# A hybrid decoder layer: top-k rounds spread by a flatter table, two late groups of stick weights copied ahead of a split, a helper's start moved

### Which function is being tuned?

```python
def stick_breaking_attention(q, k, v):                # group A, 8 heads x 128
    z = einsum('bthd,bshd->bhts', qi, k) * scale
    log_beta = where(mask, log_sigmoid(z), -inf)
    log_1m_beta = where(mask, log_sigmoid(-z), 0.0)
    tail = cumsum(log_1m_beta, reverse=True) - log_1m_beta
    w = exp(log_beta + tail)
    return einsum('bhts,bshd->bthd', w, v)

def dsa_sparse_attention(q, k, v, q_idx, k_idx, w_idx):    # group B
    ...
    _, sel = lax.top_k(score, 256)                    # per query, over causal keys
    ...
```

### What was edited?

Five edits. `LATE_ROUNDS` spreads the 28 rounds over turns 1 to 14 with one 3 and one 1 (before: four turns of 3, two of 1, and none left for turn 14). ACT copies the high halves of both `BARE` groups ahead of `split_x(1)`, DVE the low halves of both ahead of `split_chunk(1)`. PE transposes group 10 between key blocks 3 and 4 of `half_sums(0, 1)` and only group 11 after it. POOL begins with chunk 0 when `split_chunk(1)` is done and no longer when all 12 groups are transposed.

```diff
-LATE_ROUNDS = [0, 2, 3, 2, 3, 2, 2, 3, 1, 2, 3, 2, 1, 2, 2, 0]
+LATE_ROUNDS = [0, 2, 2, 3, 2, 2, 2, 2, 1, 2, 2, 2, 2, 2, 2, 0]
...
     def gpsimd(self, pool):
-        pool.wait_ge(self.turned, len(KEY_GROUPS))
+        pool.wait_ge(self.x_lo_made, 2)
...
     def scalar(self, act, rows_done):
-        self.copy_high(act, BARE[0])
+        for n in BARE:
+            self.copy_high(act, n)
         rows_done()
         self.split_x(act, 1)
-        self.copy_high(act, BARE[1])
         self.split_v(act, 1)
...
     def vector(self, dve):
-        self.copy_low(dve, BARE[0])
+        for n in BARE:
+            self.copy_low(dve, n)
         self.split_chunk(dve, 1)
-        self.copy_low(dve, BARE[1])
...
     def tensor(self, pe, weighed):
-        def half_sums(k, s):
+        def half_sums(k, s, bare=None):
...
             for j in keys:
+                if bare is not None and j == QUAD:
+                    pe.wait_ge(weighed, ST - group(bare)[0])
+                    self.turn(pe, bare)
...
-        half_sums(0, 1)
-        for n in BARE:
-            pe.wait_ge(weighed, ST - group(n)[0])
-            self.turn(pe, n)
+        half_sums(0, 1, bare=BARE[0])
+        pe.wait_ge(weighed, ST)
+        self.turn(pe, BARE[1])
         half_sums(0, 0).then_inc(self.summed, 1)
```

### What does the profiler show before the change?

How to read it: one execution, slowest core, us unless ns; L and a number is a source line. 1 busy time by engine, 2 the same in 40 slices (tenths; PEclk the granted TensorE clock), 3 DMA queues, 4 the chain that set the end, 5 groups by cost and what they waited for, 6 DMA issues and landing times. The chain is left out here.

```text
span 685.5 us, 9232 instructions; the slowest of 8 cores (675.2 to 685.5 us)
## 1 busy us (share of the span) xinstructions
PE 641.8 (94%) x3468; PEld 551.8 (80%) x3468; DVE 504.2 (74%) x689; ACT 351.7 (51%) x522; POOL 93.2 (14%) x84
## 2 busy tenths in 40 slices
PE   3999999999999999999999999899998997699994
PEld 2888677877788899898888889799998987588873
DVE  2886866678766657556575788679999983888884
ACT  4785766667766543524344446334332322755473
POOL 1001000000000010301000001322524721000000
PEclk9999999999999999799999999899999999799998
DMA  6767999988999676544311134483443300955471
GB/s 218 246 194 215 294 298 292 286 274 283 298 301 295 215 282 199 162 137 138 110 63 56 36 90 188 142 280 124 151 158 131 122 1 6 346 201 170 158 255 61
DMA packets 40843, 128.15 MB, mean 187 GB/s; under 512 B 4432, under 2 KB 10720, under 8 KB 40288
## 3 DMA queue, kind: packets, MB, share of 16 engines
q1 hardware_dynamic: 36800, 114.45, 51.7%
q0 software_dynamic: 3712, 12.60, 5.5%
q10 hardware_dynamic: 288, 0.52, 0.2%
HBM read 115.76 MB, written 11.80 MB: 186 GB/s over the span
## 5 line engine op out<-in xcount | busy, mean ns | idle before, releaser
L825 DVE TENSOR_TENSOR w_lo<-raw,w_hi 128x512 fp32r<-128x512 f32 x178 | 120.0, 691 | 57.7 <-ACT w_hi L659 56.7
L659 ACT ACTIVATE w_hi<-raw 128x512 fp32r<-128x512 f32 x178 | 109.2, 629 | 93.6 <-PE acc L1080 54.4
L1078 PE MATMUL acc<-y_hi,w_hi 128*128 128x512 f32 (+3 forms) x288 | 106.6, 370 | 12.6 <-DVE w_lo L825 12.4
L1079 PE MATMUL acc<-y_lo,w_hi 128*128 128x512 f32 (+3 forms) x288 | 105.3, 366 | 0.0
L1080 PE MATMUL acc<-y_hi,w_lo 128*128 128x512 f32 (+3 forms) x288 | 105.2, 365 | 0.0
L1078 PEld LDWEIGHTS acc<-y_hi,w_hi 128*128 128x128 f32 x288 | 54.9, 191 | 22.9 <-DVE w_lo L825 12.4
L1086 PE MATMUL quad<-w_hi,own_hi 128*128 128x512 f32 x160 | 64.7, 404 | 2.3 <-DVE w_lo L825 2.2
L1088 PE MATMUL quad<-w_hi,own_lo 128*128 128x512 f32 x160 | 63.3, 396 | 0.0
L1087 PE MATMUL quad<-w_lo,own_hi 128*128 128x512 f32 x160 | 63.2, 395 | 0.0
L1079 PEld LDWEIGHTS acc<-y_lo,w_hi 128*128 128x128 f32 x288 | 54.9, 190 | 8.7
L1080 PEld LDWEIGHTS acc<-y_hi,w_lo 128*128 128x128 f32 x288 | 54.8, 190 | 8.7
(11 more groups left out here) (295 smaller groups left out, 1500.3 us busy)
## 6 DMA issues: line engine op xcount, KB each, us to landing
raw<-in_w_own SPq DMA_DIRECT2D x54, 512.0 KB, 7.0
a_wo_raw<-in_w_out SPq DMA_DIRECT2D x32, 512.0 KB, 4.6
raw<-in_w_fold SPq DMA_DIRECT2D x16, 512.0 KB, 5.3
left<-in_w_own SPq DMA_DIRECT2D x13, 512.0 KB, 7.5
share<-in_w_own SPq DMA_DIRECT2D x13, 512.0 KB, 6.1
folded<-fold_out POOLq DMA_DIRECT2D x8, 768.0 KB, 4.7
raw<-folded SPq DMA_DIRECT2D x12, 512.0 KB, 4.1
raw<-in_x_t SPq DMA_DIRECT2D x11, 512.0 KB, 6.8
```

The lines of the kernel that those rows point to most:

```text
L659: nc.scalar.activation(w_hi[r][:, 0:width], src[:, cols], ACT.Copy).then_inc(hi_made, 1)
L825: nc.vector.tensor_tensor(w_lo[r][:, 0:width], src[:, cols], w_hi[r][:, 0:width].bitcast(F32), ALU.subtract).then_inc(lo_made, 1)
L1078: nc.tensor.matmul(out, w_hi[r][:, cols], y_hi[:, k, toks], start=k == 0, stop=False)
L1079: nc.tensor.matmul(out, w_hi[r][:, cols], y_lo[:, k, toks], start=False, stop=False)
```

### How fast was the old version?

| | before |
|---|---|
| median of 3 runs (lowest to highest) | 689.44 us (687.76 to 741.06) |
| the profiled execution: time / span of its slowest core | 687.81 us / 685.5 us |
| spans of its 8 cores | 675.2 to 685.5 us |
| PE, PEld, DVE, ACT, POOL busy, share of the span | 94%, 80%, 74%, 51%, 14% |
| the changed stage on that core, first product to last | 428.0 to 577.9 us |
| PE busy in 424 to 584 us | 150.4 of 160.0 us |

### What was expected?

PE, the busiest engine, was taken as the bound, with only its idle time and clock to win. Terms 2.8 + 1.8 + 3.9 + 2.8 = 11.3 us off the profiled 687.81 gave 676.5 us, range 673.0 to 681.0.

### Did it help?

| | before | after |
|---|---|---|
| median of 10 runs (lowest to highest) | 688.46 us (685.88 to 741.06) | 676.48 us (674.51 to 679.74) |
| the profiled execution: time / span of its slowest core | 687.81 / 685.5 us | 674.64 / 672.6 us |
| spans of its 8 cores | 675.2 to 685.5 us | 669.6 to 672.6 us |
| the changed stage on the slowest core, first product to the end of `values(15)` | 149.87 us | 138.39 us |
| the changed stage on the other cores | 147.2 to 150.1 us | 138.4 us on each |

The account below looks back on a forecast made before the run.

Parts of the forecast that it names:

- The start, -2.8: Start of the stage: PE would begin step 1 at 436.75 instead of 439.56, 2.8 us sooner.
- PE's last block at about 435.33: Start of the stage: PE's last block of the first chunk would begin at about 435.33 instead of 438.00.
- POOL's edit: Start of the stage: worth something only through DVE's split of chunk 1, 1.22 us instead of 2.38 without POOL beside it.
- The clock of step 1, -1.8: Step 1: shorter gaps of about 0.3 and 0.65 us would cause no clock fall, saving 1.8 us.
- Turn 8, -3.9: Steps 9 to 12: DVE enters turn 8 on time, `values(8)` does not wait, saving 3.9 us including low clock.
- It therefore met POOL: Turn 8 before: late DVE's third product of the keys' rotation met POOL's subtraction and took 3.31 us.
- The clock behind `values(8)`: Steps 9 to 12: 1.76 us of the 3.87 excess was low clock behind the wait before `values(8)`.
- Turn 12, -2.8: Steps 13 and 14: excess 3.11 us, of which 0.3 of wait is kept and no clock fall, saving 2.8.
- Clock at the start: Rival: the clock falls at the start's new gaps, step 1 keeps its 1.8 us, 678.3 us; chance 0.13.
- a wait in the middle: Rival: late chunk 4 or turn 12's second POOL meeting leaves a PE wait, 679.3 to 680.3 us; chance 0.13.
- the slower case: Rival: DVE on time meets POOL's subtraction in every turn, 693.5 us, or 704 with clock falls; chance 0.03.
- Less low clock in the attention stage: Rival: the shifted attention stage behind loses one or two clock falls, 673 to 675 us; chance 0.11.

Follow-up runs that it names:

- turns_together: Changed kernel with both late groups' transposes together behind `half_sums(0, 1)` again, copies in the new order; stage 138.4 us on all cores.
- copies_old: Changed kernel with ACT and DVE again splitting token chunk 1 between the two late copies, transposes still early; stage 137.7 us on all cores in both runs.
- helper_early: Changed kernel with POOL's first subtraction again beginning when all 12 groups are turned; stage 139.0 us on all cores.
- old_table_no_reads: Changed kernel with the old `LATE_ROUNDS` and POOL filling the weights' low half with zeros instead of subtracting; stage 138.4 to 138.5 us on all cores.
- start_alone: Changed kernel with the old `LATE_ROUNDS`, so only the start's edits remain; median 699.77 us, stage 143.6 to 146.7 us.
- table_alone: Kernel before with only the new `LATE_ROUNDS`; median 696.65 us beside 706.95 on the same chip, stages 140.4, 142.0 and 143.0 to 143.1 us by core.
- turn12_three: Changed kernel with a third round in turn 12 and one in turn 14; stage 140.95 us on four cores, 142.5 on three, 143.8 on the eighth.

### Why was the prediction right, and where it was not?

The forecast was 676.5 us from a sum of 11.3; the median is 676.48, and the stage lost 11.48 on its slowest core. That the median is met to 0.02 us is luck: the sum starts from the profiled 687.81, and the medians lie 688.46 - 676.48 = 11.98 apart, 0.7 more than the sum. Step by step:

- **The start, -2.8: right.** The last block began at 7.24 us (7.25 forecast), step 1 at 8.66 (8.67), 2.82 sooner. Two small terms cancelled: the gaps are 0.19 and 0.40 for 0.3 and 0.65, and the four products of the last block take 1.0 for 0.7 to 0.8.
- **What the start's edits do each: not seen.** "PE's last block at about 435.33" was worked out from both, the transposes and the copies' order. Beside POOL's edit, turns_together shows that the order without the moved transposes gives all of it, and copies_old that the moved transposes without the order give all of it and 0.7 more. That the split might fit in ahead of group 11's copies, once group 10 is turned early, was not weighed.
- **POOL's edit: right in kind.** It is worth something only through the split, 0.6 us.
- **The clock of step 1, -1.8: right in size, thin in its reason.** Step 1 takes 8.47. But the sum treated the fall behind a gap as a matter of its size alone ("the nearest rows"). Small gaps do bear it out: up to the 1.02 to 1.04 us of helper_early no core shows a fall. From 1.33 us on the size does not decide it: see the last section.
- **Turn 8, -3.9: right in size.** The third product takes 1.22 and steps 9 to 12 33.78 for 33.80. That POOL's subtractions are the cause, and not the lateness alone, is shown by old_table_no_reads. "It therefore met POOL" leaves out a step: the threes alone would have had DVE 0.55 us ahead of POOL; the 0.7 us that DVE lost in turn 7 put it behind.
- **The clock behind `values(8)`: priced, but not paid.** The sum has 1.76 us of low clock in turn 8's term. Before, core 0 kept its clock there (windows, where the other seven cores show 0.91), and PE waited for 0.48 us at `values(10)` and 2.11 at `values(12)` (timeline):

```profile
510.00:530.00 20.00, 17.86 (x111) 16.17 (x111) 19.62 (x22) 6.02 (x6) 9.39 (x3) 1.00 0.40 122
```

```profile
548.46 0.38 PE L1598 MATMUL quad<-q_parts,w_hi 128*128 128x256 f32 x1 [2.11 <-DVE w_lo L1542]
```

From `values(8)` to `values(12)` it is 36.80 us on core 0 and 36.90 to 36.96 on the others. With the old table DVE's lateness sets that stretch, and the low clock in it costs 0.1 to 0.2 us, not 1.76. start_alone says the same: of its eleven cores without a fall behind `values(12)`, six have one behind `values(8)` and five have none, and all have stages of 143.6 to 143.8. So the -3.9 and the -2.8 hold as a pair (6.7, measured 6.9); what either wait is worth without the other no run shows.
- **Turn 12, -2.8: the mis-sized term.** "I keep 0.3 us of it" was for a wait that is about 0.07; steps 13 and 14 gained 20.01 - 17.03 = 2.98. The 0.06 that the sum left (1.36 less 1.3) is close to it by two misses that cancel: the split of turn 12 ended 3.81 us after ACT's start (529.46 to 533.27) for 4.0, and the 1.36 is short by 0.16, as it is counted from a modelled end.
- **DMA: the wrong chunk.** Chunk 4 landed 11.1 us after its issue, 0.1 us after ACT was ready for it; chunk 5 was late for ACT:

```profile
463.37 1.06 ACT L1472 ACTIVATE y_lo<-raw 128x1024 fp32r<-128x1024 f32 x1 [0.38 <-DMA raw<-in_x_nat]
```

It was issued at 447.65 and took 15.7 us, more than the 14.6 that the forecast had as the upper end. No wait of PE followed.
- **The rivals.** Clock at the start, a wait in the middle and the slower case (DVE held in every turn) are out by the rows above: steps of 8.45 to 8.52 leave no room for any. Less low clock in the attention stage is out too, with 107.6 us behind the stage in both. The profiled execution came 1.9 below the forecast, 1.44 of it because its slowest core began the stage sooner, which no step had and no experiment speaks to.

The gain by core is 8.8 to 11.7 us, as the stage before was 147.2 to 150.1 long. The kernel's time goes by its slowest core, which is why a sum on that core could fit the median.

### What carries over to other kernels?

Price a stall as the wait plus the low clock behind it, but count that clock only where PE itself sets what comes next: while the late engine sets it, a slower PE waits less for it. Look for the meeting of two engines that turns a harmless lateness into the wait: here 28 rounds in another spread were worth 6.9 us without one instruction less. When several edits aim at one gap, work out each alone, also in the old order of the rest; of the three edits at the start, the copies' new order cost 0.7 us and was not needed once the transposes came early.

### What did the runs show of the hardware that was not expected?

The same gap is followed by a fall of the granted clock from 1.00 to 0.50 on some cores and not on others. Before, the gap ahead of `values(12)` was 1.33 to 1.39 us on seven cores; four of these show a fall behind it, three none. Core 4 (timeline, then windows) has none:

```profile
546.84 0.39 PE L1598 MATMUL quad<-q_parts,w_hi 128*128 128x256 f32 x1 [1.35 <-DVE w_lo L1542]
```

```profile
547.00:549.00 2.00, 2.00 (x17) 1.99 (x18) 2.00 (x2) 0.00 (x0) 0.00 (x0) 1.00 0.04 8
549.00:551.00 2.00, 2.00 (x14) 1.84 (x13) 1.93 (x4) 2.00 (x3) 0.85 (x1) 1.00 0.00 0
```

and core 5, the slowest, does, after its 1.36:

```profile
555.00:557.00 2.00, 2.00 (x17) 2.00 (x16) 1.97 (x3) 0.00 (x0) 0.00 (x0) 0.81 0.03 8
557.00:559.00 2.00, 2.00 (x8) 1.71 (x7) 1.97 (x3) 1.79 (x2) 0.65 (x1) 0.50 0.00 0
```

The 2.5 us gaps too: at the start of table_alone three different stages (140.4, 142.0, 143.1) follow from one gap of 2.52, and in turn12_three four cores of eight keep the clock. A fall costs 1.6 to 3.1 us by such differences (1.6 and 2.7 in table_alone, 3.1 on the longest core of start_alone, 146.7 beside 143.6). What decides it, none of the runs shows: cores with the same instructions and the same gap differ. So a gap of 1.3 to 2.5 us should be priced as a wait with a chance of a fall, and on 8 cores the slowest is likely to have it.
